# A hybrid attention and convolution block on eight cores: weights loaded in pieces behind the first input tiles, and a new order of transposes, scaling and stores in the first stage

### What does this kernel compute?

```python
def rmsnorm(x, g):
    return x * rsqrt(mean(x * x, -1) + EPS) * g

# per batch element: x is (4096, 1024) float32
h = rmsnorm(x, norm_g)
q, k, v, z_a, lr_f, lr_b, b_gate, c_gate, h_c, z_c = split(h @ w_in)   # w_in is (1024, 7200)
# (A) 4 heads of gated linear attention, forward and backward, dk 128, dv 256;
#     the decay of each key channel comes from lr_f, lr_b (rank 16) through w_gk_f, w_gk_b
y_a = rmsnorm_head(gla_fwd + gla_bwd) * silu(z_a)
# (B) gated convolution, 1024 channels, width 3 along the sequence
y_c = b_gate * (conv3(c_gate * h_c) + conv_b) * silu(z_c)
out = rmsnorm(x + concat(y_a, y_c) @ w_out, final_g)
```

### What was edited?

- `wc` is loaded in four pieces (one for each of the four products of a unit), each with its semaphore; `whd` in eight. The first four pieces of `wc` are issued once the third tile of x has landed, those of the second buffer once the sixth tile has landed. The low-rank weights `wlr` go out ahead of them.
- The first head's `whd` goes out one piece every four convolution products, from product 16 on, where it was issued whole at product 24. Later heads' pieces go out one a chunk; later `wc` pieces are spread as well.
- In the loop of tiles TensorE runs the low-rank product and the first convolution product ahead of the tile's transposes, and the second product behind them. Before, the transposes came first.
- VectorE scales the whole of each of the first four tiles; ScalarE scales its half only from the fifth on.
- The loads of x run two tiles further ahead of the stores of `yc` in SyncE's queue.

```diff
-        s_wc = [sem("wc%d_loaded" % i) for i in range(2)]
+        s_wc = [[sem("wc%d_%d_loaded" % (i, j)) for j in range(4)] for i in range(2)]
...
# TensorE
-                    if g == 0 and part == 0:
-                        e.wait_ge(s_wc[c % 2], 16 * (c // 2 + 1))
+                    if g == 0:
+                        e.wait_ge(s_wc[c % 2][part], 16 * (c // 2 + 1))
...
                 for t in range(NT):
+                    if t >= 4:
+                        if t % 4 == 0:
+                            lowrank(t // 4 - 1)
+                        conv_part(2 * (t - 4))
                     b = before(("x", t))
-                    e.wait_ge(s_xa, t + 1)
                     e.wait_ge(s_xd, t + 1)
+                    if t >= 4:
+                        e.wait_ge(s_xa, t - 3)
                     for c in range(KC):
                         ins = e.transpose(...)
                     ins.then_inc(full_s[b], 1)
                     if t >= 4:
-                        if t % 4 == 0:
-                            lowrank(t // 4 - 1)
-                        conv_part(2 * (t - 4))
                         conv_part(2 * (t - 4) + 1)
...
# ScalarE
                     if t >= 4:
                         e.wait_ge(*full(("x", t - 4)))
-                    e.wait_ge(s_rstd, t + 1)
-                    e.activation(out=xn[t % 4][:, 0:512], ...).then_inc(s_xa, 1)
+                        e.wait_ge(s_rstd, t + 1)
+                        e.activation(out=xn[t % 4][:, 0:512], ...).then_inc(s_xa, 1)
...
# VectorE
-                        e.tensor_scalar(out=xn[t % 4][:, 512:1024], in0=xt[t % 6][:, 512:1024], ...
+                        left = 512 if t >= 4 else 0
+                        e.tensor_scalar(out=xn[t % 4][:, left:D], in0=xt[t % 6][:, left:D], ...
...
# GpSimd
+                def load_wc(c, part):
+                    if c >= 2:
+                        e.wait_ge(*full(("conv", 4 * unit_of(c - 2, NG - 1) + part)))
+                    e.dma_start(out=wc[c % 2][:, part, :, :]..., in_=w_cv_d[c, :, part, :]).then_inc(s_wc[c % 2][part], 16)
+
+                def load_whd(h, k):
+                    if h and k == 0:
+                        e.wait_ge(*full(("vz_lo", h * NG - 1)))
+                    e.dma_start(out=whd[:, k, :], in_=w_hd_d[h, :, k, :]).then_inc(s_whd, 16)
+
+                e.wait_ge(s_x[2], 16)
+                for part in range(4):
+                    load_wc(0, part)
...
-                load_wc(0)
-                load_wc(1)
...
+                e.wait_ge(s_x[5], 16)
+                for part in range(4):
+                    load_wc(1, part)
...
                 for p in range(4 * U_END[0]):
-                    if p == 24:
-                        load_whd(0)
+                    if p >= 16 and p % 4 == 0 and p < 16 + 4 * KC:
+                        load_whd(0, p // 4 - 4)
                     conv_part(p)
-                load_wc(2)
-                load_wc(3)
+                for part in range(4):
+                    load_wc(2, part)
...
+                        if h == 0 and j <= 4:
+                            load_wc(3, j - 1)
...
-                        load_whd(h + 1)
                         for n in range(NT):
...
+                            if n < KC:
+                                load_whd(h + 1, n)
...
-                                if p % (4 * NG) == 6 and 4 <= c + 1 < KC:
-                                    load_wc(c + 1)
+                                if p % (4 * NG) in (6, 10, 14, 18) and 4 <= c + 1 < KC:
+                                    load_wc(c + 1, p % (4 * NG) // 4 - 1)
...
# SyncE
                     if t >= 6:
-                        e.wait_ge(s_xa, t - 5)
                         e.wait_ge(s_xd, t - 5)
+                    if t >= 10:
+                        e.wait_ge(s_xa, t - 9)
                     e.dma_start(out=xt[t % 6][:], in_=x_d[t * 128:(t + 1) * 128, :]).then_inc(s_x[t % 6], 16)
...
                 for t in range(2, NT):
                     load_x(t)
-                    if t >= 8:
-                        store_after(2 * (t - 8))
-                        store_after(2 * (t - 8) + 1)
-                for p in range(2 * (NT - 8), 2 * NT):
+                    if t >= 10:
+                        store_after(2 * (t - 10))
+                        store_after(2 * (t - 10) + 1)
+                for p in range(2 * (NT - 10), 2 * NT):
                     store_after(p)
```

More of the change, by code:

```diff
@@ L33, in build @@
     cols_d = nc.dram_tensor("cols", [128, NCOL], F32, kind="ExternalInput").ap()
-    w_cv_d = nc.dram_tensor("w_cv", [KC, 128, 4 * KC * 128], F32, kind="ExternalInput").ap()
-    w_hd_d = nc.dram_tensor("w_hd", [NH, 128, KC * 768], F32, kind="ExternalInput").ap()
+    w_cv_d = nc.dram_tensor("w_cv", [KC, 128, 4, KC * 128], F32, kind="ExternalInput").ap()
+    w_hd_d = nc.dram_tensor("w_hd", [NH, 128, KC, 768], F32, kind="ExternalInput").ap()
     w_lr_d = nc.dram_tensor("w_lr", [128, KC * 32], F32, kind="ExternalInput").ap()
@@ L335, in q_proj @@
                         if r % NG == 0:
-                            e.wait_ge(s_whd, 16 * (h + 1))
+                            e.wait_ge(s_whd, 16 * KC * (h + 1))
                         for k in range(KC):
@@ L562, in _ @@
                         e.wait_ge(*full(("x", t - 4)))
-                    e.wait_ge(s_rstd, t + 1)
-                    e.activation(out=xn[t % 4][:, 0:512], in_=xt[t % 6][:, 0:512], func=AF.Copy, scale=stat_cols(t)[2]).then_inc(s_xa, 1)
+                        e.wait_ge(s_rstd, t + 1)
+                        e.activation(out=xn[t % 4][:, 0:512], in_=xt[t % 6][:, 0:512], func=AF.Copy, scale=stat_cols(t)[2]).then_inc(s_xa, 1)
                     if t >= 6:
@@ L725, in _ @@
                 e.tensor_scalar(out=nbias[:], in0=bgk, scalar1=-1.0, scalar2=None, op0=ALU.mult).then_inc(s_nb, 1)
-                e.wait_ge(s_cst, 4)
+                e.wait_ge(s_cst, 3)
                 for c in range(KC):
@@ L742, in _ @@
                         e.wait_ge(s_rstd, t + 1)
-                        e.tensor_scalar(out=xn[t % 4][:, 512:1024], in0=xt[t % 6][:, 512:1024], scalar1=stat_cols(t)[2], scalar2=None,
+                        left = 512 if t >= 4 else 0
+                        e.tensor_scalar(out=xn[t % 4][:, left:D], in0=xt[t % 6][:, left:D], scalar1=stat_cols(t)[2], scalar2=None,
                                         op0=ALU.mult).then_inc(s_xd, 1)
@@ L966, in _ @@
                                 pattern=[[-1, 128]], channel_multiplier=1).then_inc(s_cst, 1)
-                e.memset(wg[:], 0.0).then_inc(s_cst, 1)
[L968 to L981, removed]
-                load_wc(0)
-                load_wc(1)
+                e.dma_start(out=wlr[:].rearrange("p k r -> p (k r)"), in_=w_lr_d).then_inc(s_wlr, 16)
+                e.memset(gexp[:], 1.0).then_inc(s_cst, 1)
+                def load_wc(c, part):
+                    if c >= 2:
+                        e.wait_ge(*full(("conv", 4 * unit_of(c - 2, NG - 1) + part)))
+                    e.dma_start(out=wc[c % 2][:, part, :, :].rearrange("p k c -> p (k c)"), in_=w_cv_d[c, :, part, :]
+                                ).then_inc(s_wc[c % 2][part], 16)
+                def load_whd(h, k):
[5 more added lines that the diff above has]
+                    load_wc(0, part)
+                e.memset(wg[:], 0.0).then_inc(s_cst, 1)
                 e.memset(rm[:], 1.0).then_inc(s_cst, 1)
                 e.memset(pmask[:], 1.0).then_inc(s_cst, 1)
+                e.wait_ge(s_x[5], 16)
+                for part in range(4):
+                    load_wc(1, part)
                 e.wait_ge(s_cst, 6)
@@ L1074, in _ @@
                         decay_ends(r)
-                        if h == NH - 1:
-                            if j in (1, 2):
-                                load_wo(j - 1)
+                        if h == NH - 1 and j in (1, 2):
+                            load_wo(j - 1)
+                        if h == 0 and j <= 4:
+                            load_wc(3, j - 1)
                         bwd_casts("S_hi", r - 1)
@@ L1270 @@
         "cols": f(np.concatenate([col(norm_g), col(gla_norm_g), col(b_gk_f), col(b_gk_b), col(conv_w), col(conv_b)], axis=1)),
-        "w_cv": f(w_cv.transpose(0, 3, 1, 2, 4)).reshape(KC, 128, -1),
-        "w_hd": f(w_hd.transpose(0, 2, 1, 3)).reshape(NH, 128, -1),
+        "w_cv": f(w_cv.transpose(0, 3, 1, 2, 4)).reshape(KC, 128, 4, -1),
+        "w_hd": f(w_hd.transpose(0, 2, 1, 3)),
         "w_lr": f(blk(OLR, 32).transpose(1, 0, 2)).reshape(128, -1),
```

### Where does the old version spend its time?

The page is one execution under the profiler, slowest core; times in us unless marked ns, Lnnn a source line. Parts: engine busy times, 40 slices in busy tenths (PEclk is TensorE's granted clock), DMA queues, the critical chain, the costliest instruction groups (busy, mean ns, idle before and its releaser), DMA issues.

```text
span 1281.1 us, 23398 instructions; the slowest of 8 cores (1271.3 to 1281.1 us)
## 1 busy us (share of the span) xinstructions
PE 1187.3 (93%) x6384; PEld 577.5 (45%) x6384; DVE 776.6 (61%) x1313; ACT 696.0 (54%) x1553; POOL 416.1 (32%) x630
## 2 busy tenths in 40 slices
PE   1997999999999999999999999999999898889996
PEld 1453444444545444454544445444444344444442
DVE  2574766675656767666676776655776464353332
ACT  4775737774545677554557765556677343331211
POOL 2031342234545323355432334545232322120000
PEclk9998999999999999999999999999999899989998
DMA  9245304003231101332410105144344335656652
GB/s 218 82 128 145 116 21 104 34 34 77 68 92 51 46 34 51 61 88 65 98 36 34 50 18 120 67 152 157 67 111 145 107 116 206 200 212 205 215 202 93
DMA packets 57326, 132.18 MB, mean 103 GB/s; under 512 B 4944, under 2 KB 33776, under 8 KB 55408
## 3 DMA queue, kind: packets, MB, share of 16 engines
q1 hardware_dynamic: 49600, 97.04, 22.8%
q0 software_dynamic: 7600, 33.66, 11.0%
HBM read 101.41 MB, written 46.14 MB: 115 GB/s over the span
## 4 chain that ended last, share of the span: by engine, by line
PE 79%; DMA 7%; DVE 4%; issue 4%; ACT 3%; POOL 1%; SPq 1%; DVEq 0%; ACTq 0%; POOLq 0%
PE ps L287 29%; PE ps L358 17%; PE ps L492 15%; PE ps L344 4%; PE ps L338 4%; DMA xt<-x 3%; DMA x<-x 2%; DMA r<-w_out 1%; PE ps L299 1%; PE ps L391 1%; DVE t L717 1%; PE ps L401 1%; PE ps L458 1%; PE ps L443 1%; PE ps L453 1%
## 5 line engine op out<-in xcount | busy, mean ns | idle before, releaser
L287 PE MATMUL ps<-hT,wc 128*128 128x512 bf16 x2048 | 467.3, 382 | 3.7 <-DVE T L826 3.7
L287 PEld LDWEIGHTS ps<-hT,wc 128*128 128x128 bf16 x2048 | 199.0, 98 | 225.2 <-issue 14.5
L358 PE MATMUL ps<-whd,hT 128*128 128x512 bf16 x1024 | 232.7, 381 | 3.0 <-DVE t2r L800 3.0
L492 PE MATMUL ps<-wo,yt 128*128 128x512 bf16 x896 | 210.4, 388 | 0.0
L1024 POOL TENSOR_TENSOR yc<-t,sgz 128x512 bf16<-128x512 f32 x64 | 84.8, 1325 | 240.5 <-DVE t L720 236.5
L1060 POOL TENSOR_SCALAR sf<-T,Dall 128x256 bf16<-128x256 f32 x124 | 114.3, 922 | 128.0 <-DVE T L852 126.9
L358 PEld LDWEIGHTS ps<-whd,hT 128*128 128x128 bf16 x1024 | 98.0, 98 | 119.7 <-issue 13.0
L1052 POOL TENSOR_SCALAR sbs<-T,Dall 128x256 bf16<-128x256 f32 x124 | 113.0, 922 | 77.1 <-DVE T L826 75.0
L492 PEld LDWEIGHTS ps<-wo,yt 128*128 128x128 bf16 x896 | 88.3, 100 | 104.1 <-issue 9.0
L705 DVE TENSOR_TENSOR sgz<-ps,sgz 128x512 f32<-128x512 f32 x64 | 44.3, 692 | 142.2 <-ACT sgz L551 142.2
L926 DVE TENSOR_TENSOR r<-ps,x 128x512 f32<-128x512 f32 x64 | 44.0, 690 | 136.1 <-PE ps L492 95.5
(11 more groups left out here) (105 smaller groups left out, 1812.5 us busy)
## 6 DMA issues: line engine op xcount, KB each, us to landing
xt<-x SPq DMA_DIRECT2D x32, 512.0 KB, 5.7
x<-x SPq DMA_DIRECT2D x32, 512.0 KB, 5.8
out<-r POOLq DMA_DIRECT2D x32, 512.0 KB, 3.3
t_scratch<-t2r SPq DMA_DIRECT2D x24, 512.0 KB, 2.6
t2r<-t_scratch SPq DMA_DIRECT2D x24, 512.0 KB, 3.8
wc<-w_cv POOLq DMA_DIRECT2D x8, 1024.0 KB, 9.8
yT_scratch<-yc SPq DMA_DIRECT2D x64, 128.0 KB, 2.0
yt<-yT_scratch SPq DMA_DIRECT2D x16, 512.0 KB, 6.4
```

The source lines that it names most:

```text
L287: ins = e.matmul(ps[:, b, :], lhsT=wc[c % 2][:, part, k, :], rhs=hT[:, g, k, :], start=(k == 0), stop=(k == KC - 1))
L358: ins = e.matmul(ps[:, b + j, :], lhsT=hT[:, group_of(r), k, tt * 128:(tt + 1) * 128], rhs=whd[:, k, 256:768], start=(k == 0), stop=(k == ...
L492: ins = e.matmul(ps[:, b, :], lhsT=lhsT, rhs=wo[:, wo_at(c), half * 512:(half + 1) * 512], start=(c == 8), stop=(c == 7))
```

### What were the times without the change?

| what | value |
|---|---|
| time, median of 3 runs | 1288.45 us (1287.84 to 1425.82) |
| profiled execution: its own time, its span | 1282.62 us, 1281.1 us |
| spans of the 8 cores | 1271.3 to 1281.1 us |
| PE busy | 1187.3 us, 93% of the span |
| DVE, ACT, POOL busy | 776.6, 696.0, 416.1 us |
| chain that ended last | PE 79%, DMA 7%, DVE 4%, issue 4%, ACT 3% |
| DMA in the first 1/40 of the span | busy 9 tenths, 218 GB/s |

### What was expected?

The prediction took TensorE (busy 93%) to bound the kernel, except two first-stage stretches bound by loads of x. It summed 7 + 11 - 1 = 17 us to forecast 1271 us, 80% between 1260 and 1283.

### What happened to the run time?

Faster: a run takes 1.0% less time than it did.

The changed kernel takes 1273.53 us (median; 1271.57 to 1274.75). The ratio to the kernel before is 0.9898, 95% interval 0.9875 to 0.9922: about 13 us less, 1.0%. The ratios here leave out executions in which a whole die ran at a lower clock; the kernel before had some of those, and without them the mean span of the cores is 1278.0 us before (12 executions) and 1266.0 us changed (4). The profiled execution took 1274.75 us; its slowest core spans 1272.9 us.

The account below looks back on a forecast made before the run.

Parts of the forecast that it names:

- The 3 MB head load holds up two tiles of x: First stage, load issued whole at 91.09: TensorE idles and restarts slowly, about 11 us; smaller, earlier loads remove nearly all.
- The first low-rank product can begin near 21 us: Start of the first stage: if x keeps its place, ScalarE's chain lets this product begin near 21, not 31.70.
- The start could win some 10 us at the first low-rank product; I take 7: Start of the first stage: x shares about 218 GB/s with 4 MB of convolution weights; 7 us of a possible 10.
- The sum that made 7 of 10 seem fair: Start: six x tiles and 2 MB of weights are 5.2 MB, 24 us at 218 GB/s; all weights first wins nearly nothing.
- One product, not two, hides the evacuation of a group's last tile: 1 us: First-stage groups: the 1.23 us evacuation hides behind one product of about 1.8 us; 1 us lost over eight groups.
- The later loads are off the path: Loads after those of the first stage: claimed off the path, with no term in the sum.
- 7 + 11 - 1: Whole kernel: 7 us from the start, 11 from the head load, less 1 for evacuations; 17 us saved.
- the stall, the other large term: First stage, at the 3 MB head load beside two tiles of x: about 11 us, nearly all to be removed.

### Why the time came out as it did

The first stage takes the 32 tiles of x in eight groups of four. Each group begins with a low-rank product on TensorE; convolution products follow, whose weights lie in two buffers.

The main cause of the gain: TensorE no longer waits for x in the middle of the first stage. In the kernel before two groups there took 27.2 and 19.7 us; now every group from the second on takes 17.5. From the second group's low-rank product to the end of the last it takes 107.2 us and not 118.5 (means of 8 cores), 11.3 of the 13 us that the kernel won. Two parts of the change meet in it: the first head's weights come in eight pieces, and the loads of x are issued two tiles sooner. Put into the kernel before alone, the eight pieces (all at the old place) cut those 118.5 us to 111.0; with everything of the change but the pieces, the first head's weights whole, the stretch took 109.2; with everything but the two tiles of lead it took 113.6. Pieces alone thus win 7.5 us, the change without pieces 9.3 and without the lead 4.9: the parts overlap, and their shares do not add up.

Point by point:

- *The 3 MB head load holds up two tiles of x, and pieces with an earlier issue remove about 11 us.* Right in place, mechanism and size (11.3). The prediction did not say why a whole load starves x: by the records the two queues pass about as many packets each, 12.3 KB of weights for 4.1 KB of x.
- *The first low-rank product can begin near 21 us.* Right: 20.5 us, from 28.9. What the later weights gave to this and what VectorE's scaling of the whole first tiles gave was not tried apart.
- *The start could win some 10 us at the first low-rank product; I take 7.* This is the step that failed: the start was worth 2.6 us, by the second low-rank product (46.0 us from 48.6). The sum ended the argument at the first product of the first group and weighed only what weights do to x. The second unit of products needs the second buffer, and there it was x that starved the weights: pieces with packets of 1.8 KB beside x's 4 KB, with 16 tiles of x issued by 42 us. The last piece took 24.36 us to land. With the eleventh and later tiles held back until then, it took 16.78 us, the second low-rank product started at 40.8 us, and the stage ended at 147.9 us and not 153.2. That is 8 us at the second group against the kernel before, close to the 7 that had been written down. The sum that made 7 of 10 seem fair, six tiles of x and 2 MB of weights as 5.2 MB or 24 us at 218 GB/s, also mixed two counts: the rate counts weights as they land, the 2 MB are bytes at the source. As they land the sum is 4.2 MB, or 19 us.
- *One product, not two, hides the evacuation of a group's last tile: 1 us.* Nothing: groups take 17.5 us with either order, and with the old order put back the stage ends at 153.2 us, as with the new.
- *The later loads are off the path.* By the waits, nearly: in the forward half of the third head TensorE stood 8.5 us and not 6.6 for VectorE's state update on core 5. But 14.0 us are won at the first head's first product and 9.9 at the end of the profiled execution (means of cores); over all executions that were counted it is 12.0 us (1278.0 to 1266.0), so some 2 us are lost behind the stage. Of the 4.1 us between 14.0 and 9.9, 3.0 are time at half the clock, by an estimate: adding up the records at a granted clock of 0.5 (1.2 of 2.4 GHz) and halving their time, cores lose 19.1 us behind the first stage and not 16.1. Most of that is in the same half. Core 3 there, first before and then changed (stretch: busy us of PE, PEld, DVE, ACT, POOL; then granted clock, DMA share, GB/s):

```profile
750.00:897.00 147.00, 137.34 (x743) 69.38 (x740) 90.33 (x167) 79.56 (x209) 69.03 (x101) 0.99 0.39 108
```

```profile
735.00:885.00 150.00, 140.01 (x752) 70.65 (x751) 92.28 (x173) 80.05 (x205) 73.51 (x113) 0.97 0.42 104
```

  In three cores of the changed kernel (3, 6 and 7) the clock fell behind a stop of TensorE of 2.0 us, some 77 us into this half; in the kernel before, the same stop of 2.0 us was there in all eight cores and the clock held in each. But the clock of these three held in the forward half of the second head, where it fell in the other five, and in seven cores of the kernel before: that fall has partly moved from one head to the next. What moved it was not tried, and it is one execution of each kernel. Whether the later loads have a part in the loss stays open.

So 17 us were forecast as 7 + 11 - 1, and the stage gave 2.6 + 11.3 + 0, near 14; the measured ratio makes it 13. That 1273.53 us lies so near the forecast of 1271 does not bear out the start: its term was 4.4 us too large, and the stall, the other large term, was sized right.

### What carries over to other kernels?

Before a big load is placed beside a stream that is needed just in time, compare the packets of the two queues: here the one with the larger packets took the bytes, and pieces with shorter rows handed the share to the other side. Count a load that is converted on the way by the bytes that it reads: its packets held an engine that long. When a start is moved forward, follow it to the second thing it needs: prefetch that runs past its need then takes the rate from what is waited for, and one wait that holds it back returned 5.3 us here. A lead of two tiles is worth having where loads are issued just in time, even when their usual landing time seems to fit.

### What was not expected of the hardware?

- Two DMA queues at work together passed nearly the same number of packets at each of three sizes: 89 of 12.3 KB beside 79 of 4.1 KB, 348 of 6.1 KB beside 345 of 3.6 KB, and 474 of 1.8 KB beside 477 of 3.6 KB.
- A packet of weights that is read as float32 and lands as bf16 took the time of the bytes read: 12.3 KB landed took 1.24 us of an engine, 4.1 KB of x 0.21 us.
- Twice the packets for the same 33.66 MB raise the queue's share of the engines' time from 11.0% to 14.6% of the span.
- The same stop of TensorE, 2.0 us at the same place, was followed by a stretch at a granted clock of 0.5 in three cores of one kernel and in none of the other; in those three the clock had held through the second head, where it fell in the others.
